# Letting projections for the two-map heads run inside their own head

**Trace summary.** One profiled execution on the slowest core, in us unless ns is written; L12 is line 12 of the kernel. 1 busy time (PEld: TensorE's weight loads), 2 busy tenths in 40 slices (PEclk: granted clock), 3 DMA queues, 4 the chain that ended last, 5 costly groups with the idle time before them and its releaser, 6 DMA issues.

```text
span 3131.0 us, 49242 instructions; the slowest of 8 cores (3122.3 to 3131.0 us)
## 1 busy us (share of the span) xinstructions
PE 3019.6 (96%) x16972; PEld 1506.1 (48%) x16972; DVE 1602.3 (51%) x2469; ACT 1090.6 (35%) x1952; POOL 781.4 (25%) x704
## 2 busy tenths in 40 slices
PE   4899899999999999999999999999999999999998
PEld 2445566666655444444444444444444444444443
DVE  6767655555563214756665323256566650003765
ACT  4676666666675222122222111122222220111322
POOL 3422200000001331122222111122222221111776
PEclk8999999999999999999999999999999999999999
DMA  8231346455595778644444456644444444555653
GB/s 206 86 70 36 67 72 93 81 81 74 103 146 167 205 185 196 125 89 86 90 84 92 150 173 182 181 94 89 87 86 90 85 82 158 170 170 180 207 199 143
DMA packets 100258, 388.20 MB, mean 124 GB/s; under 512 B 10192, under 2 KB 26832, under 8 KB 83504
## 3 DMA queue, kind: packets, MB, share of 16 engines
q0 software_dynamic: 33344, 209.14, 35.1%
q1 hardware_dynamic: 66672, 175.90, 17.5%
HBM read 469.35 MB, written 101.19 MB: 182 GB/s over the span
## 4 chain that ended last, share of the span: by engine, by line
PE 89%; DVE 4%; issue 3%; ACT 2%; DMA 1%; POOL 0%; DVEq 0%; ACTq 0%; SPq 0%; POOLq 0%
PE psall L802 32%; PE psall L854 19%; PE psall L615 8%; PE psall L750 7%; PE psall L869 5%; PE psall L700 4%; PE psall L681 3%; PE psall L635 3%; PE psall L782 3%; DMA arena<-xT 1%; DVE arena L1169 1%; DVE arena L1216 1%; PE psall L877 1%; PE psall L646 1%; PE psall L624 1%
## 5 line engine op out<-in xcount | busy, mean ns | idle before, releaser
L802 PE MATMUL psall<-arena 128*128 128x512 bf16 x4592 | 991.6, 379 | 0.6 <-ACT arena L1029 0.6
L802 PEld LDWEIGHTS psall<-arena 128*128 128x128 bf16 x4592 | 449.2, 98 | 542.6 <-issue 1.2
L854 PE MATMUL psall<-arena 128*128 128x512 bf16 x2816 | 608.3, 379 | 0.0
L615 PE MATMUL psall<-arena 128*128 128x512 bf16 x1600 | 478.2, 381 | 9.8 <-DVE arena L1169 8.6
L854 PEld LDWEIGHTS psall<-arena 128*128 128x128 bf16 x2816 | 275.5, 98 | 332.6 <-issue 0.6
L1029 ACT ACTIVATE arena<-psall 128x512 f32<-128x512 f32 x246 | 147.0, 598 | 663.5 <-PE psall L802 659.9
L984 ACT ACTIVATE arena<-psall 128x512 bf16<-128x512 f32 (+3 forms) x640 | 319.1, 534 | 144.5 <-PE psall L681 75.6
L1457 DVE TENSOR_TENSOR arena<-psall,arena 128x512 f32<-128x512 f32 x64 | 41.3, 687 | 488.9 <-PE psall L854 488.9
L700 PE MATMUL psall<-arena 128*128 128x129 bf16 x2176 | 226.0, 220 | 7.1 <-DVE arena L1241 6.2
L1078 ACT ACTIVATE arena<-arena,cstt 128x1024 bf16<-128x1024 f32 x32 | 36.9, 1152 | 550.9 <-DVE arena L1457 550.9
L681 PE MATMUL psall<-arena 128*128 128x512 bf16 (+3 forms) x640 | 221.2, 347 | 7.0 <-ACT arena L984 4.5
(11 more groups left out here) (179 smaller groups left out, 3484.8 us busy)
## 6 DMA issues: line engine op xcount, KB each, us to landing
arena<-hbuf SPq DMA_DIRECT2D x96, 512.0 KB, 7.0
arena<-w_gate POOLq DMA_DIRECT2D x44, 1024.0 KB, 7.9
arena<-w_up POOLq DMA_DIRECT2D x44, 1024.0 KB, 7.9
arena<-wdbuf POOLq DMA_DIRECT2D x64, 704.0 KB, 4.6
hbuf<-arena SPq DMA_DIRECT2D x64, 512.0 KB, 5.0
wdbuf<-w_down POOLq DMA_DIRECT2D x32, 704.0 KB, 13.1
arena<-w_in POOLq DMA_DIRECT2D x17, 1024.0 KB, 11.1
arena<-xT SPq DMA_DIRECT2D x16, 1024.0 KB, 9.9
```

What stands on the lines that cost most here:

```text
L615: mm = pe.matmul(ps[b], lhsT=wB[wi % 3][:, k, c0:c0 + 128], rhs=uT[:, k, tc * 512:tc * 512 + 512], start=k == 0, stop=k == 15)
L802: mm = pe.matmul(ps[bank], lhsT=weights[:, k0 + k, c0:c0 + 128], rhs=u[:, k, :], start=first and k == 0, stop=done and k == 7, skip_group_ ...
L854: mm = pe.matmul(ps[bb[t]], lhsT=wd[hf][q % 3][:, f, :], rhs=aT[:, 22 * half + f, t * 512:t * 512 + 512], start=first and f == 0, stop=not ...
```

**Old kernel.**

| what | value |
| --- | --- |
| time before, median of 3 runs | 3136.12 us |
| profiled execution: its own time / its span | 3132.79 / 3131.0 us |
| TensorE matmul busy | 3019.6 us, 96% of the span |
| VectorE / ScalarE / GpSimd busy | 1602.3 (51%) / 1090.6 (35%) / 781.4 us (25%) |
| score matmuls (L681) of the eight heads | 640, started from 368.9 to 975.1 us |
| exponentials of the scores (L984, ScalarE) | 640, 319.1 us busy, 534 ns mean |
| projection matmuls of q and k (L615) | 1600, 478.2 us busy |
| chain that ended last | PE 89%, DVE 4%, issue 3%, ACT 2%, DMA 1% |

**Computes.**

```python
u = rms_norm(h, g_attn)
z = u @ w_in                      # columns: [swa q | swa k | swa v | diff q | diff k | diff v]
qa, ka, va, qd, kd, vd = split(z)
ya = swa_sink_attention(rms(qa), rms(ka), va)        # window of 128, 16 heads
# group B, per head: causal over all 2048 tokens, two maps c = 0, 1
sc = einsum('bqhcd,bkhcd->bhcqk', rms(qd), rms(kd)) * scale
sc = where(dist >= 0, sc - slope * dist, -inf)
pr = softmax(sc)
od = (pr[:, :, 0] - lam * pr[:, :, 1]) @ vd
yd = rms_norm(od, g_sub) * (1 - lam_init)
h = h + concat(ya, yd) @ w_out
h = h + (silu(u2 @ w_gate) * (u2 @ w_up)) @ w_down   # u2 = rms_norm(h)
h = h + sigmoid(rms_norm(h) @ w_ple_gate) * rms_norm(p @ w_ple_proj)
```

**Modification.** Four things change together. The filler list of a head now has, for the next head, its first two token chunks of q and k, then values and the last two chunks mixed (`next_head`), and a head stops with an amount `left[h]` of filler unissued, which runs in the next head ahead of that head's own filler. `need` issues whatever a score or value step still lacks. For head 7 the banks (4, 5) serve the second map only in chunk 3. The load of y over `uT` is split into two token halves: the second half, and the first two blocks of the output weights, are loaded later.

```diff
--- before.py
+++ after.py
@@ -62,6 +62,8 @@
         self.nev = 0
         self.ntp = 0
         self.nod = 0
+        self.done = set()
+        self.forced = []
         self.build()
 
     def step(self, *s):
@@ -104,6 +106,19 @@
             self.spend(c)
             self.credit -= self.clk - t0
 
+    def need(self, *keys):
+        for key in keys:
+            while key not in self.done:
+                if self.fil:
+                    c, fn = self.fil.pop(0)
+                    fn()
+                    self.spend(c)
+                else:
+                    i = min(range(len(self.soon)), key=lambda a: self.soon[a][0])
+                    self.clk = max(self.clk, self.soon[i][0])
+                    self.settle()
+                self.forced.append(key)
+
     def fill_all(self):
         self.credit = 0.0
         while self.fil:
@@ -134,7 +149,11 @@
         def ss():
             self.step('ss', me['ch'], self.rbank())
             self.clk += 432
-            self.later(900, lambda: self.step('fin', me['ch']))
+            self.later(900, fin)
+
+        def fin():
+            self.step('fin', me['ch'])
+            self.done.add((dst, tc))
 
         return [(216, lambda k=k: mm(k)) for k in range(16)]
 
@@ -149,6 +168,7 @@
             self.step('vm', me['vc'], i, k)
             if i == nt - 1 and k == 15:
                 self.step('vout', me['vc'])
+                self.done.add(dst)
 
         return [(ncol * 0.43, lambda i=i, k=k: mm(i, k)) for i in range(nt) for k in range(16)]
 
@@ -161,6 +181,16 @@
             out += self.qk_chunk(wi, 0, tc, ('dq', h))
             out += self.qk_chunk(wi, 128, tc, ('dk', h))
         return out + self.wload(wi + 3)
+
+    def next_head(self, h, wi, pr, vwi, half):
+        qk = lambda tc: self.qk_chunk(wi, 0, tc, ('dq', h)) + self.qk_chunk(wi, 128, tc, ('dk', h))
+        v = lambda j: self.v_chunk(vwi, 0, 256, j * 2, ('dv', pr, j)) if vwi is not None else []
+        if half == 0:
+            return qk(0) + qk(1) + v(0) + v(1) + v(2) + v(3) + qk(2) + qk(3) + self.wload(wi + 3)
+        out = qk(0) + qk(1) + v(4) + v(5) + qk(2) + v(6) + v(7)
+        if vwi is not None:
+            out += self.wload(vwi + 3)
+        return out + qk(3) + self.wload(wi + 3)
 
     def pair_v(self, pr, wi, half):
         out = []
@@ -215,22 +245,21 @@
         self.local_group(1)
         vw = {1: 7, 2: 10, 3: 13}
         qw = [5, 8, 9, 11, 12, 14, 15, 16]
+        left = [2800, 5600, 8400, 11200, 14000, 21000, 14000, 0]
         for h in range(7):
             if h == 0:
                 self.head_zero(1, lambda: self.step('aug', 1))
             else:
                 self.step('aug', h + 1)
-            if h < 6:
-                pr = h // 2 + 1
-                if h % 2 == 0:
-                    self.step('ones', pr)
-                self.fil += self.pair_v(pr, vw[pr], h % 2)
-            self.fil += self.head_qk(h + 1, qw[h + 1])
+            pr = h // 2 + 1
+            if h % 2 == 0 and h < 6:
+                self.step('ones', pr)
+            self.fil += self.next_head(h + 1, qw[h + 1], pr, vw[pr] if h < 6 else None, h % 2)
             if h == 6:
                 self.step('gramload')
-            self.diff_head(h)
+            self.diff_head(h, left[h])
         self.fil += self.gram()
-        self.diff_head(7)
+        self.diff_head(7, left[7])
         self.ring = 0
         self.tail = len(self.steps)
         self.rbank = lambda: 6
@@ -271,10 +300,10 @@
             back(*q.pop(0))
         self.fill_all()
 
-    def diff_head(self, h):
+    def diff_head(self, h, left):
         bnd = 1600.0
         attn = 2 * sum((512 - max(0, j - 4 * c) * 128) * 0.84 for c in range(4) for j in range(4 * c + 4))
-        ratio = max(0.0, (self.fill_cost() - 8 * bnd) / attn)
+        ratio = max(0.0, (self.fill_cost() - left - 8 * bnd) / attn)
         q = []
 
         def front(c, m, j):
@@ -289,6 +318,7 @@
         def back(c, m, j, i):
             if j == 0:
                 self.fill(bnd)
+            self.need(('dv', h // 2, j // 2))
             self.step('val', i, h, c, m, j)
             n = 512 - max(0, j - 4 * c) * 128
             self.spend(n * 0.42)
@@ -318,12 +348,14 @@
             self.step('hook', h, c)
             for m in range(2):
                 for j in range(4 * c + 4):
+                    self.need((('dq', h), c), (('dk', h), c))
                     q.append((c, m, j, front(c, m, j)))
                     if len(q) > 3:
                         back(*q.pop(0))
         while q:
             back(*q.pop(0))
-        self.fill_all()
+        if left == 0:
+            self.fill_all()
 
     def gram(self):
         out = [(4000, lambda: None), (4500, lambda: None)]
@@ -388,6 +420,7 @@
     for st_ in plan.steps:
         if st_[0] == 'score':
             sc_end[st_[2]] = st_[1]
+    last_mm_of = lambda tc: max(i for i, c in enumerate(QK) if c[2] <= tc)
     DVE_CASTS = min(i for i, c in enumerate(QK) if c[0] >= 8)
 
     ARENA_B = 204 * 1024
@@ -506,8 +539,8 @@
         def wide(ap, n):
             return bass.AP(ap.tensor, ap.offset, [list(ap.ap[0]), [1, 4], [0, n]])
 
-        def O_of(h, m):
-            b0 = (6, 4)[m] if h == 7 else 6
+        def O_of(h, c, m):
+            b0 = (6, 4)[m] if h == 7 and c == 3 else 6
             return psall[:, b0 * 512:(b0 + 2) * 512].rearrange("p (a b) -> p a b", a=4, b=256), b0
 
         units = [(0, 0), (1, 0), (0, 1), (1, 1)] + [(rp, hf) for rp in range(2, 8) for hf in range(2)]
@@ -535,7 +568,7 @@
         set_of = lambda hf, blk: bufs[1 if hf == 1 and blk < 4 else 0]
 
 
-        d_cst, d_cb, d_tbl, d_gram = sem("d_cst"), sem("d_cb"), sem("d_tbl"), sem("d_gram")
+        d_cst, d_cb, d_ty, d_gram = sem("d_cst"), sem("d_cb"), sem("d_ty"), sem("d_gram")
         d_x, d_wB, d_kd = sems("d_x", 6), sems("d_wB", 3), sems("d_kd", 2)
         d_aug, d_yst, d_ys, d_yT = sems("d_aug", 2), sems("d_yst", 2), sems("d_ys", 3), sems("d_yT", 2)
         d_wC, d_xc, d_ht = sems("d_wC", 2), sems("d_xc", 4), sems("d_ht", 3)
@@ -688,13 +721,13 @@
                     elif kind == 'val':
                         i, h, c, m, j = p[1:]
                         jk = max(0, j - 4 * c)
-                        O, ob = O_of(h, m)
+                        O, ob = O_of(h, c, m)
                         V = vd[((h // 2) % 2) * 2 + h % 2]
                         if j == 0:
                             w.wait_ge(*free[ob])
                             w.wait_ge(*free[ob + 1])
-                            w.wait_ge(s_vout, vc_of['dv', h // 2, 7] + 1)
                             w.wait_ge(s_vones, 2 + 2 * (h // 2 + 1))
+                        w.wait_ge(s_vout, vc_of['dv', h // 2, j // 2] + 1)
                         w.wait_ge(s_exp, i + 1)
                         for q in range(jk, 4):
                             mm = pe.matmul(O[:, q, 0:129], lhsT=ebuf[i % 6][:, (q - jk) * 128:(q - jk) * 128 + 128],
@@ -744,7 +777,7 @@
                         if k == 15:
                             w.wait_ge(s_ys, 32)
                         else:
-                            w.wait_ge(*((d_yT[0], 112) if k < 14 else (d_yT[1], 16)))
+                            w.wait_ge(*((d_yT[pr], 112) if k < 14 else (d_ty, 48)))
                     for t in range(2):
                         c0 = (2 * pr + t) * 512
                         mm = pe.matmul(ps[bb[t]], lhsT=wC[n // 2 % 2][:, k, (n % 2) * 128:(n % 2) * 128 + 128],
@@ -1210,7 +1243,7 @@
                             dve.tensor_copy(out=vd[v0 + 1][:, tb0:tb0 + nt, 0:128], in_=src[:, :, 128:256]).then_inc(s_vout, 1)
                     elif kind == 'lscore':
                         i, g, n, par, kb, b = p[1:]
-                        w.wait_ge(d_tbl, 16)
+                        w.wait_ge(d_ty, 16)
                         w.wait_ge(s_sc, i + 1)
                         w.wait_ge(s_exp, i - 2)
                         dve.tensor_tensor(out=ta[i % 3], in0=ps[b], in1=tbl[:, (0 if kb == n else 1) * 4 + g * 2 + par, :],
@@ -1232,7 +1265,7 @@
                     elif kind == 'out':
                         i, h, c, m = p[1:]
                         o = h * 4 + c
-                        O = O_of(h, m)[0]
+                        O = O_of(h, c, m)[0]
                         r4 = smc(nev % 4 * 2)
                         w.wait_ge(s_val, i + 1)
                         dve.reciprocal(out=r4, in_=O[:, :, 128]).then_inc(s_rec, 1)
@@ -1618,10 +1651,10 @@
                                                in_=w_down[q // 2][:, q % 2 * 22:q % 2 * 22 + 22, :]).then_inc(d_wdc, 16)
                             else:
                                 pool.dma_start(out=wgbuf[piece // 5], in_=w_pgp[piece // 5]).then_inc(d_wdc, 16)
-                    if kind == 'hook' and p[1:] == (6, 0):
+                    if kind == 'hook' and p[1:] == (6, 3):
                         free_w(15)
                         pool.dma_start(out=wC[0], in_=w_out[0]).then_inc(d_wC[0], 16)
```

(19 more changed lines are left out.)

**Predicted.** TensorE was taken to bound the stage, with idle time in heads 6 and 7 to fill. 5 us there, plus 1.5 from earlier heads' ends, minus 1 for lost banks: about 6 us faster, 3130 us, 8 times in 10 between 3122 and 3138.

**Outcome.** The edit cost 1.0% of the run time.

The changed kernel is slower: 3196.65 us median (3155.05 to 3694.24) against 3135.31 us, and by the ratio of undisturbed executions 1.010, 95% interval 1.0054 to 1.0146. (In some executions of either kernel half of the chip runs at a lower clock and the median falls among them, so the ratio leaves them out; the two profiled executions, 3160.16 and 3132.79 us, are a fair pair.)

What follows compares the result with a forecast made beforehand.

Steps and rivals of the forecast that it cites:

- The rival: Head 7's first projections: block 16, requested late, lands after 11.1 us, holding TensorE some 10 us; ends near 3141 us.
- The gain in the last two heads: Heads 6 and 7: moved projections cover TensorE's idle 8.2 us, leaving about 3, so some 5 us come back.
- The sum: Whole change: 5 + 1.5 - 1, about 6 us faster, or 3130 us.
- the ends of heads 0 to 5: Ends of the earlier heads: remaining filler covers the drain, giving perhaps another 1 to 2 us, summed as 1.5.
- the 6.5 us: Carried filler: the gains of 5 us in heads 6 and 7 and 1.5 us at earlier heads' ends.
- The loss of head 7's second pair of accumulator banks: Head 7, chunks 0 to 2: a map waits for the previous one's evacuation, mostly covered by filler; 1 us off.
- The later loads of y: Two halves of y have the longer head 7 to arrive in; nothing charged.

**Why the prediction was wrong.**

**The cause of the outcome.** The forecast was 3130 us, some 6 us faster. The kernel became 1.0% slower instead (ratio 1.010; 3160.16 against 3132.79 us in the profiled executions) because TensorE stops once in the middle of head 6 and waits for weight block 16 of the input projection: 18.9 us on the slowest core, 14.0 to 17.8 us on the others, and 3 us more of half clock behind it on the slowest. With that block in a buffer of its own, requested earlier, and every matmul left in place, the wait was gone and the kernel took 3135.89 us. This gives back about 24 us of the 27.

**The rival had the mechanism, and I gave it too little weight and too low a price.** The prediction named this as the strongest way to end slower: the last values move into head 6, so the block that takes their buffer is requested only then. It priced it at some 10 us, from a median landing of 11.1 us. That step failed: the request went out at 867.2 us instead of 799.9, when six copies had gone into the same queue in the 26 us before, and landed after 30.1 us. Nor did the price follow from its own terms: TensorE asked for the block 11.4 us after the request, so that with a landing of 11.1 us it would not have waited at all. With three of these copies issued earlier and the request left at its place (866.2 us) it landed after 9.6 us, in time. So it took both: a buffer freed late, and a queue full at that moment. The median over 17 loads was no price for this load; in the kernel before, one of them had already taken 23.9 us. The Trainium skill, "DMA: Bandwidth & Descriptors", section "Two DMAs through the same engine are not ordered", says that within one queue of a DMA engine descriptors start in order; the trace agrees: the packets of block 16 started at 889.6 us, when those of the three copies of `w_down` in front of it were nearly all started (the last at 889.8 us), and at 867.4 us where these copies had been issued earlier.

**The gain in the last two heads was sized too high.** The prediction let 5 us of idle time in heads 6 and 7 come back. With the wait for block 16 out of the way these heads were idle for 8.7 us instead of 10.0: 1.3 us came back. The forecast read the idle time there as scores waiting for exponentials, but these waits were only a third of it. Waits of TensorE in heads 6 and 7 before the change, and the largest with block 16 in its own buffer:

```profile
PE psall L681 <- ACT arena L984: 3.3, 7, 0.8
PE psall L729 <- DVE arena L1282: 2.2, 2, 1.9
...
PE psall L700 <- DVE arena L1241: 0.9, 2, 0.6
```

```profile
PE psall L736 <- DVE arena L1277: 3.4, 5, 1.3
```

The waits of scores for exponentials (L984) did vanish from these heads, as forecast. The 2.2 us are the small embedding product waiting for VectorE. But the waits of the value matmuls (L700 before, L736 in that run) for VectorE to empty the accumulator rose from 0.9 to 3.4 us and took most of the gain.

**The sum had no term for the new order of the list in the earlier heads.** I added 1 to 2 us for the ends of heads 0 to 5, where filler now covers the drain. The filler carried from a head into the next did that: against the same kernel with nothing carried over, their idle time fell from 22.6 to 16.4 us. But the new order had raised it from 8.6 to 22.6 us first, so the net had the wrong sign: with block 16 in its own buffer TensorE's busy time in these heads fell by 20.3 us (475.7 to 455.4), and their length by only 12.5 (484.3 to 471.8). Value matmuls wait there 10.1 us instead of 5.2 for VectorE to empty the accumulator. One such wait in the changed kernel, on VectorE's timeline and then TensorE's:

```profile
618.30 0.74 DVE L1227 SCALAR_TENSOR_TENSOR arena<-psall,drv,arena 64x512 bf16<-64x512 f32 x1 [2.23 <-ACT arena L997]
619.06 0.76 DVE L1229 SCALAR_TENSOR_TENSOR arena<-psall,drv,arena 64x512 bf16<-64x512 f32 x1
619.85 0.18 DVE L1271 RECIPROCAL sm<-psall 128x4 f32<-128x4 f32 x1
620.14 0.69 DVE L1274 TENSOR_TENSOR arena<-psall,sm 128x512 f32<-128x512 f32 x1
```

```profile
618.63 1.03 PE L648 MATMUL psall<-arena 128*128 128x512 bf16 x4
620.97 0.39 PE L733 MATMUL psall<-arena 128*128 128x129 bf16 x4 [1.32 <-DVE arena L1274]
```

The scaling of a finished chunk of q or k, 0.74 and 0.76 us, stands in VectorE's order ahead of the reciprocal and the evacuation, and TensorE waits 1.32 us. Scalings stood there before the change too. In the 17 such waits of the changed stage VectorE spent, between the last value matmul and the reciprocal, 10.1 us on scalings, 7.7 us on splitting squares into two parts for their sum and 5.3 us on normalizing finished rows; in the 12 waits before the change it was 6.1, 7.7 and nothing. I had taken no row of VectorE into the sum.

**What the parts are worth.** With nothing carried over, the rest of the change made the stage 19.4 us longer (607.3 to 626.7 us). Most of it, 15.5 us, fell in heads 0 to 5 (484.3 to 499.8 us), which the banks of head 7 and the later loads do not touch. The carry then gave 14.5 us back (to 612.2, with block 16 out of the way), more than twice the 6.5 us that I had put on it but not enough. My forecast compared the carry with the kernel before and never priced the new order that comes with it.

**What held.** The loss of head 7's second pair of accumulator banks, which I charged with 1 us, went with 0.4 to 0.5 us of waiting in head 7 where carried filler covered it, and 4.1 us where none was carried; no run changes the banks alone. The later loads of y cost nothing that shows: the part behind the stage took 2156.6 us against 2154.8 before.

**What stays open.** Why some 5 us of the stage remain with the carry and without the wait. They are idle time (25.1 us instead of 18.6), above all waits for the accumulator to be emptied, which grew from 6.2 to 13.5 us. More filler at the boundary of two maps cut these waits to 2.7 us and made the kernel slower by some 9 us, since other waits grew and the clock fell twice. The old order of the list, with 7 us less carried out of head 5, cut them to 11.3 us and made the stage no shorter (614.0 us against 612.2). So neither remedy gives the 5 us back, and no run changes the order alone.

**What to carry to other kernels.**

When work is moved later in a list, ask for each buffer that it reads last: who is waiting to load into it, when is that load needed, and what stands ahead of it in its queue at that moment. Price such a load with the longest landing in the trace or the copies queued in front of it, not with the median. And filler brings work to other engines: before moving matmuls to a boundary where an accumulator must be emptied, see what the engine that empties it will then have in front.

**What the runs showed of the hardware.**

The price of a stop is more than its length. TensorE's granted clock was 1.00 until the wait, in which it fell; the stretch of the wait and the one behind it, on core 1 of the changed kernel:

```profile
882.00:897.00 15.00, 0.00 (x0) 0.00 (x0) 0.00 (x0) 0.00 (x0) 0.00 (x0) 0.53 0.96 136
897.00:904.00 7.00, 6.55 (x28) 3.31 (x29) 0.00 (x0) 1.25 (x3) 0.00 (x0) 0.54 0.00 0
```

It stayed at half (1.2 of 2.4 GHz) for 6 us after the matmuls had begun again, which cost 3 us: with block 16 in its own buffer heads 6 and 7 were 21.9 us shorter on this core, 18.9 of waiting and 3.0 of busy time. The Trainium skill, "TensorE: Matmul & The Clock Gate", section "What's actually happening", says that an idle TensorE is throttled to the lower clock and that activity releases it; the trace agrees, with matmuls of 0.63 us at first and 0.38 us from 903.4 us on.
